# Where the squares of a residual are summed: eight products on TensorE, or VectorE's sums and one product

## The chip, the cores and the metric

One core of one Trainium2 chip runs the whole kernel. The metric is device time in microseconds (us), the median of three runs. Lower is better.

## The reference

A decoder trunk of two layers over 512 positions and 1024 features, in float32. Layer 0 is a Conformer convolution module, layer 1 differential attention with 8 heads; each ends with a gated ConvFFN. The part in question is the join of the attention's output projection and the second ConvFFN:

```python
x = x + (o.reshape(b, s, N_HEADS * V_DIM) @ w_o[j])
# conv_ffn(x, norm_g, w_in, dw_w, dw_b, w_out)
h = x * lax.rsqrt(jnp.mean(x * x, axis=-1, keepdims=True) + EPS) * norm_g
u = causal_depthwise_conv(h @ w_in, dw_w, dw_b)     # width 3
gate, up = u[..., :D_FF], u[..., D_FF:]             # D_FF = 2816
x = x + (jax.nn.silu(gate) * up) @ w_out
```

## The kernel before

The residual `x` lies transposed in SBUF, as `KT` = 8 tiles of 128 features by 512 positions. The weights come in one stream, cut into units of 128 x 2048 floats (1 MB), through a ring of two slots. Every product is made in three passes: a weight or an activation is split into `hi` (ScalarE writes it rounded) and `lo` (VectorE subtracts `hi` from the original), and TensorE adds hi x hi, hi x lo and lo x hi. A weight unit makes two output tiles (two PSUM banks), 8 k-steps each, so it is 48 matmuls. `tiles` counts finished output tiles, `w_lo_done` units whose `lo` half is ready, `banks_free` units whose banks may be written; TensorE's `begin(n)` waits for the last two to reach n + 1.

All engines run in program order, and they meet only through such semaphores. Each engine's program is written out by hand, so the order of work on one engine is the order of its code.

The normalisation of the ConvFFN is put off: TensorE multiplies the unnormalised `x * gain` (`xg_hi`, `xg_lo`) with the weights, and VectorE multiplies each result tile by `rs` = 1/rms afterwards. `rs` needs the sum of the squares over all 1024 features: over the 8 tiles and then over the partitions. The sum over the partitions is a product with a matrix of ones into bank `NORM`. ScalarE takes the root of it (`ms`, in `mean_square`), VectorE the reciprocal (`inverse_root`, `rs`).

At the join (`projection_end` on ScalarE and VectorE):

- TensorE ends the output projection tile by tile: four tiles of one k-step, then three of one k-step (`WO_LAST`), then one of three k-steps, which waits until the residual tile 2 has been read out of its bank.
- VectorE adds each tile to `x` (L1169), makes `xg_lo` of the tile before it (L910), and between them makes the rest of the `lo` half of the first FFN unit (`split_rest(0)`, L1161, three of eight k-steps; the first five, `PART`, were made during attention, L1245). `split_rest(1)`, the same for the second unit, comes last.
- ScalarE makes `xg_hi` (L632) and the square (`sq`, a ring of two tiles, L635). A square waits for its slot, and so for the product that read the slot.
- TensorE takes each square with a product of its own, `square_add` (L1421): ones times the square, added up in bank `NORM` over the eight. Two stand before the seventh tile of the projection, two behind the eighth, and four inside the first unit of the FFN (`SQUARE_AT`).
- `banks_free` goes up by one behind each pair of residual tiles, so the first FFN unit waits for tile 5, though its banks 0 and 1 held tiles 0 and 1.

Call the units of the second ConvFFN unit 0, unit 1, unit 2. In `ffn`, VectorE waits for `rs`, and then works unit by unit: `unit(0, 0)` multiplies the two tiles of unit 0 by `rs` (L1196), adds the taps of the convolution (L1203, L1206) on top of ScalarE's tap (L771), multiplies with the silu (L1210) and makes `act_lo` (L1212). Then `unit(0, 1)` begins on unit 1: its first tile times `rs`, and behind that the `lo` half of the weights of unit 2 (L894). This is the first split of unit 2, and TensorE's unit 2 waits for it.

Of the kernel before, what the change touches and what calls it, by code (L numbers as in the profile page):

```python
# [24 lines left out]
F32 = mybir.dt.float32  # L25
# [122 lines left out]
    FILL.setdefault(10 + 10 * n // (4 * HELD), []).append(("held",) + divmod(n, HELD))  # L148
ENDING = [("held", m, HELD) for m in range(4)] + [("last", m, k) for m in range(3) for k in (PART, PART + 1)]
FILL.update({LEAD: ENDING[0:2], LEAD + 1: ENDING[2:3], LEAD + 3: ENDING[3:7], LEAD + 5: ENDING[7:10]})  # L150
SQUARE_AT = {0: 4, 2: 5, 4: 6, 5: 7}
FIRST_PIECES = [0, 2, 1, 3]
PART_ADDED = {3: 0, 5: 1, 8: 2, 10: 3}
LETTER = {"A": 0, "B": 1, "C": 2}
# [44 lines left out]
def trunk(nc, x_t, stream, params, lambdas, out_t):  # L199
    with ExitStack() as ctx:  # L200
# [3 lines left out]
        def sem(name):  # L204
            return ctx.enter_context(nc.semaphore(name))
# [5 lines left out]
        def put(name, at, shape, dtype=F32):  # L211

            size = 2 if dtype == BF16 else 4
            end = at + -(-math.prod(shape[1:]) * size // 64) * 64
            return nc.alloc_sbuf_tensor_at(name, shape, dtype, offset=at)[(slice(None),) * len(shape)], end
# [53 lines left out]
        UP = SEQ + FTAPS - 1  # L269
        ffn_u, at = put("ffn_u", own_area, [P, 4, UP])  # L270
        ffn_t, at = put("ffn_t", at, [P, 4, SEQ])

        CP = SEQ + TAPS - 1
        conv_u, at = put("conv_u", conv_area, [P, KT, CP])
# [133 lines left out]
        oT_l = sem("oT_l")  # L408
        part_done = sem("part_done")
        w_hi_first = sem("w_hi_first")  # L410
        part_added = sem("part_added")
        out_s = sem("out_s")

# [189 lines left out]
        def _(act):  # L603
# [25 lines left out]
            def xg_tile(stage, k, square=True):  # L629

                scale = p(gains[stage][0], gains[stage][1] + k) if gains[stage] else 1.0
                act.activation(xg_hi[:, k, :], x[:, k, :], ACT.Copy, scale=scale).then_inc(xg_hi_done, 1)  # L632
                if square:
                    act.wait_ge(sq_added, SQ[stage] + k + 1)
                    act.activation(sq[:, k % 2, :], x[:, k, :], ACT.Square).then_inc(sq_done, 1)  # L635
# [108 lines left out]
            def projection_end():  # L744
                for k in range(KT):
                    act.wait_ge(x_new, SQ["ffn1"] - KT + k + 1)
                    if k == 0:
                        act.wait_ge(tiles, TILE0 + 2 * FIRST["wo"] + 2)
                    xg_tile("ffn1", k)
                    if k == 2:  # L750
                        split_rest(0)
                split_rest(1)
# [134 lines left out]
        def _(dve):  # L887
# [271 lines left out]
            def split_rest(j):  # L1159
                dve.wait_ge(w_hi_done, FIRST["in", 1, 0] + j + 1)  # L1160
                dve.tensor_tensor(w_lo[:, j, PART * 2 * P:SLOT], w_raw[:, j, PART * 2 * P:SLOT],  # L1161
                                  w_hi[:, j, PART * 2 * P:SLOT].bitcast(F32), sub).then_inc(w_lo_done, 1)

            def projection_end():
                dve.wait_ge(part_added, 4)
                for k in range(KT):
                    dve.wait_ge(tiles, TILE0 + 2 * FIRST["wo"] + k + 1)
                    b = bank[k if k < 4 else WO_LAST[k - 4]][:, :]
                    dve.tensor_tensor(x[:, k, :], b, x[:, k, :], ALU.add).then_inc(x_new, 1)  # L1169
                    if k:  # L1170
                        xg_lo_tile("ffn1", k - 1)
                    if k % 2:
                        dve.wait_ge(x_new, SQ["ffn1"] - KT + k + 1)
                        dve.sem_inc(banks_free, 1)
                    if k == 3:
                        split_rest(0)
                xg_lo_tile("ffn1", KT - 1)
                split_rest(1)

            def ffn(layer, next_stage):  # L1180
# [45 lines left out]
            def dense(g, q):  # L1226
                if g == GROUPS:
                    if q == 2:
                        split_weights(FIRST["wo"] + 1, 1)
                    if q in PART_ADDED:  # L1230
                        tile = PART_ADDED[q]
                        dve.wait_ge(part_done, tile + 1)
                        dve.tensor_tensor(x[:, 4 + tile, :], bank[tile][:, :], x[:, 4 + tile, :], ALU.add).then_inc(part_added, 1)
                    if q in (6, 7, 11, 12):
                        j, half = divmod((6, 7, 11, 12).index(q), 2)
                        cols = slice(half * SLOT // 2, (half + 1) * SLOT // 2)
                        dve.wait_ge(w_hi_done, FIRST["wo"] + RING + j + 1)
                        got = dve.tensor_tensor(wo_lo[:, j, cols], w_raw[:, j, cols], wo_hi[:, j, cols].bitcast(F32), sub)
                        if half == 1:
                            got.then_inc(w_lo_done, 1)  # L1240
                    if q in (16, 21):
                        j = (16, 21).index(q)
                        cols = slice(0, PART * 2 * P)
                        dve.wait_ge(w_hi_first, j + 1)
                        own.mark(dve.tensor_tensor(w_lo[:, j, cols], w_raw[:, j, cols], w_hi[:, j, cols].bitcast(F32), sub))  # L1245
                    return
                n = FIRST["kqv"] + 3 * g + q // 8
                if n + 1 == FIRST["wo"]:
# [126 lines left out]
        def _(pe):  # L1375
# [11 lines left out]
                pe.wait_ge(w_lo_done, n + 1)  # L1387
                pe.wait_ge(banks_free, n + 1)

            def unit(n, j, hi, lo, count, late=0, ready=None, between=None, at=None, begun=False, each=None):  # L1390


                if begun:
                    pe.wait_ge(w_first_lo, 1)
                else:
                    begin(n)
                early = count - late
                order = [(m, k) for m in range(2) for k in range(early)]
                if late <= 2:
                    order += [(m, k) for m in range(2) for k in range(early, count)]  # L1400
                else:
                    order += [(m, k) for k in range(early, count) for m in range(2)]
                for m, k in order:
                    if ready and m == 0:
                        ready(k)
                    got = passes(bank[2 * j + m][:, :], j, m, k, hi, lo, 0, count - 1)
                    if k == count - 1:
                        got.then_inc(tiles, 1)
                    if between and (m, k) == (0, at):
                        between()  # L1410
                    if each and m == 0:
                        each(k)

            def square_sum(stage_n):
                pe.wait_ge(sq_added, 2 + KT * (stage_n + 1))
                pe.matmul(bank[NORM][:, :], ones[:, :], sq_sum, start=True, stop=True).then_inc(norm_mm, 1)

            def square_add(k):

                pe.wait_ge(sq_done, SQ["ffn1"] + k + 1)  # L1420
                pe.matmul(bank[NORM][:, :], ones[:, :], sq[:, k % 2, :], start=(k == 0), stop=(k == KT - 1),  # L1421
                          skip_group_check=True).then_inc(norm_mm if k == KT - 1 else sq_added, 1)

            def xg_ready(stage):
                return lambda k: pe.wait_ge(xg_lo_done, XG[stage] + k + 1)
# [7 lines left out]
            def first_ready(k):  # L1433
                if k == KT // 2:
                    begin(0)
                xg_ready("conv")(k)

            unit(0, 0, xg_hi, xg_lo, KT, 4, first_ready, begun=True)
            unit(1, 1, xg_hi, xg_lo, KT, between=lambda: square_sum(0), at=1)
            with pe.Fori(1, KT // 2) as i:  # L1440
# [50 lines left out]
            def ffn(layer):  # L1491
                hi, lo = xg_hi, xg_lo
                for c, count in enumerate(CHUNKS):
                    n0 = FIRST["in", layer, c]
                    i0 = 0
                    if c == 0:
                        if layer == 0:
                            unit(n0, 0, hi, lo, KT, 2, xg_ready("ffn0"), lambda: square_sum(1), KT - 3)
                        else:
                            unit(n0, 0, hi, lo, KT, 2, xg_ready("ffn1"), each=lambda k: k in SQUARE_AT and square_add(SQUARE_AT[k]))  # L1500
                        unit(n0 + 1, 1, hi, lo, KT)
                        i0 = 1
                    with pe.Fori(i0, count // 2) as i:
                        for j in range(2):
                            unit(n0 + 2 * i + j, j, hi, lo, KT)
                    a0 = 2 + KT + layer * FT + sum(CHUNKS[:c])
                    residual_units(FIRST["out", layer, c], act_hi, act_lo, count, 2, lambda k: pe.wait_ge(a_lo_done, a0 + k + 1))

            ffn(0)

# [134 lines left out]
            for tile in range(4):  # L1645
                passes(bank[tile][:, :], tile // 2, tile % 2, KT - 1, act_hi, act_lo, 0, KT - 1, wo_hi, wo_lo).then_inc(tiles, 1)
            for m in range(3):
                if m == 2:
                    square_add(0)
                    square_add(1)  # L1650
                passes(bank[WO_LAST[m]][:, :], m // 2, m % 2, KT - 1, act_hi, act_lo, PART, KT - 1).then_inc(tiles, 1)
            pe.wait_ge(x_new, SQ["ffn1"] - KT + 3)
            for k in range(PART, KT):
                got = passes(bank[WO_LAST[3]][:, :], 1, 1, k, act_hi, act_lo, PART, KT - 1)
            got.then_inc(tiles, 1)
            square_add(2)
            square_add(3)
            ffn(1)


# [61 lines left out]
```

## Time and profile before

| | before |
|---|---|
| median of 3 runs | 1203.21 us (1203.08 to 1204.93) |
| the profiled execution, its own time | 1204.0 us |
| its span, first to last instruction | 1202.2 us |
| mean granted TensorE clock | 0.989 of full |
| TensorE busy | 1172.7 us |
| VectorE busy | 795.7 us |
| ScalarE busy | 558.6 us |
| residual's squares on TensorE (L1421) | 829.6 to 842.9 us |

Times in the rows count from the start of the span. TensorE's matmuls overlap in their records: a record of a 512-column product lasts 0.39 us, while the next starts 0.23 us after it. So the cost of a matmul is read from start to start, and not from its duration.

### The profile page before, as it was taken

To read this page: it belongs to the slowest core of one execution; us is meant where nothing else is said; L and a number is where in the kernel's file an instruction comes from. 1 tells how busy PE (TensorE), PEld (TensorE's weight loads), DVE (VectorE), ACT (ScalarE), POOL (GpSimd) and SP (SyncE) were. 2 spreads that over 40 slices of the span, in tenths; PEclk is the share of its full clock that TensorE was granted. 3 is DMA by queue.
4 is the path that set the end of the run, shared out by engine and by line. 5 is a ranking of instruction groups with operands and counts; after the bars stand their busy time and mean duration, and the time that the engine had idled before them with its cause. 6 is when DMAs were issued, how large, how long until landed. Compare 5 with 4: busy or idle time off the path is not lost.

```text
span 1202.2 us, 16669 instructions
## 1 busy us (share of the span) xinstructions
PE 1172.7 (98%) x6134; PEld 994.6 (83%) x6134; DVE 795.7 (66%) x1098; ACT 558.6 (46%) x941; POOL 61.6 (5%) x77
## 2 busy tenths in 40 slices
PE   8998969999999999999999999999999999999998
PEld 7787948888888888887999999886888888888887
DVE  6999574676537663667567777876676457653763
ACT  6297864444214431344656656555444124421441
POOL 0000002000000000001212022200000000000000
PEclk9998969999999999999999999999999999999999
DMA  6897602233322333222321221221233322332222
GB/s 226 322 356 281 216 0 70 71 105 105 105 90 85 105 105 105 70 87 88 126 85 38 71 71 48 88 76 36 70 105 105 105 75 101 105 105 88 87 79 96
DMA packets 23239, 130.79 MB, mean 109 GB/s; under 512 B 2704, under 2 KB 2832, under 8 KB 12048
## 3 DMA queue, kind: packets, MB, share of 16 engines
q1 hardware_dynamic: 23184, 130.04, 31.7%
q8 instruction: 36, 0.59, 0.2%
q14 instruction: 19, 0.16, 0.0%
HBM read 124.74 MB, written 17.09 MB: 118 GB/s over the span
## 4 chain that ended last, share of the span: by engine, by line
PE 81%; DVE 10%; ACT 6%; issue 2%; DMA 0%; POOL 0%; SPq 0%; POOLq 0%; DVEq 0%; ACTq 0%
PE bank L1382 66%; PE bank L1544 8%; PE bank L1459 2%; DVE w_lo L894 1%; DVE conv_c L986 1%; ACT conv_c L698 1%; ACT u L682 1%; PE bank L1594 1%; PE bank L1578 1%; DVE conv_b L986 1%; DVE w_lo L902 1%; ACT w_hi L615 1%; ACT prob L856 1%; DVE small L1306 1%; PE bank L1421 1%
## 5 line engine op out<-in xcount | busy, mean ns | idle before, releaser
L1382 PE MATMUL bank<-xg_hi,w_hi 128*128 128x512 f32 x832 | 327.0, 393 | 1.8 <-DVE xg_lo L910 1.4
L1382 PE MATMUL bank<-xg_lo,w_hi 128*128 128x512 f32 x832 | 323.8, 389 | 0.0
L1382 PE MATMUL bank<-xg_hi,w_lo 128*128 128x512 f32 x832 | 323.8, 389 | 0.0
L615 ACT ACTIVATE w_hi<-w_raw 128x2048 fp32r<-128x2048 f32 x79 | 150.6, 1907 | 147.2 <-PE bank L1382 147.1
L894 DVE TENSOR_TENSOR w_lo<-w_raw,w_hi 128x2048 fp32r<-128x2048 f32 x79 | 182.7, 2313 | 32.6 <-ACT w_hi L615 32.6
L771 ACT ACTIVATE ffn_t<-ffn_u,par 128x512 f32<-128x512 f32 x88 | 71.9, 817 | 268.7 <-DVE ffn_u L1196 268.7
L1382 PEld LDWEIGHTS bank<-xg_hi,w_hi 128*128 128x128 f32 x832 | 156.2, 188 | 37.0 <-DVE xg_lo L910 1.9
L1382 PEld LDWEIGHTS bank<-xg_lo,w_hi 128*128 128x128 f32 x832 | 156.2, 188 | 33.4 <-issue 1.7
L1382 PEld LDWEIGHTS bank<-xg_hi,w_lo 128*128 128x128 f32 x832 | 156.2, 188 | 32.8
L1382 PE MATMUL bank<-act_hi,w_hi 128*128 128x512 f32 x448 | 177.1, 395 | 4.2 <-DVE act_lo L1126 4.0
L1382 PE MATMUL bank<-act_lo,w_hi 128*128 128x512 f32 x448 | 175.1, 391 | 0.0
L1382 PE MATMUL bank<-act_hi,w_lo 128*128 128x512 f32 x448 | 175.1, 391 | 0.0
L1544 PE MATMUL bank<-w_hi,xg_hi 128*128 128x256 f32 x384 | 112.9, 294 | 0.0
L1544 PE MATMUL bank<-w_hi,xg_lo 128*128 128x256 f32 x384 | 108.4, 282 | 0.0
L1544 PE MATMUL bank<-w_lo,xg_hi 128*128 128x256 f32 x384 | 108.4, 282 | 0.0
L1382 PEld LDWEIGHTS bank<-act_hi,w_hi 128*128 128x128 f32 x448 | 84.6, 189 | 25.2 <-issue 5.7
L1203 DVE SCALAR_TENSOR_TENSOR ffn_t<-ffn_u,par,ffn_t 128x512 f32<-128x512 f32 x88 | 65.9, 749 | 56.1 <-ACT ffn_t L771 56.1
L1382 PEld LDWEIGHTS bank<-act_hi,w_lo 128*128 128x128 f32 x448 | 84.5, 189 | 17.9
L1382 PEld LDWEIGHTS bank<-act_lo,w_hi 128*128 128x128 f32 x448 | 84.6, 189 | 17.3 <-issue 0.2
L1141 DVE TENSOR_TENSOR x<-bank,x 128x512 f32<-128x512 f32 x48 | 33.0, 689 | 91.9 <-PE bank L1382 91.9
L1196 DVE TENSOR_TENSOR ffn_u<-bank,rs 128x512 f32<-128x512 f32 x88 | 60.5, 688 | 41.7 <-PE bank L1382 41.4
L1206 DVE SCALAR_TENSOR_TENSOR ffn_t<-ffn_u,par,ffn_t 128x512 f32<-128x512 f32 x88 | 66.2, 752 | 12.5 <-DVE ffn_t L1203 12.2
(183 smaller groups left out, 1448.0 us busy)
## 6 DMA issues: line engine op xcount, KB each, us to landing
w_raw<-stream SPq DMA_DIRECT2D x87, 1024.0 KB, 4.9
band_rows<-band SPq DMA_DIRECT2D x20, 576.0 KB, 9.5
xg_band<-band_rows SPq DMA_DIRECT2D x11, 576.0 KB, 6.2
w_raw<-stream SPq DMA_DIRECT2D x8, 768.0 KB, 4.2
band_sb<-band_rows SPq DMA_DIRECT2D x6, 576.0 KB, 15.2
band<-band_sb SPq DMA_DIRECT2D x5, 624.0 KB, 10.3
x<-x_t SPq DMA_DIRECT2D x8, 256.0 KB, 6.2
out_t<-x SPq DMA_DIRECT2D x8, 256.0 KB, 2.0
```

The source lines that it names most:

```text
L615: act.activation(w_hi[:, j, :], w_raw[:, j, :], ACT.Copy).then_inc(w_hi_done, 1)
L682: got = act.activation(u2[r * CH:(r + 1) * CH, n + g, 0:at.shape[-1]], at, ACT.Copy)
L771: act.activation(ffn_t[:, 2 * j + s, :], ffn_u[:, 2 * j + s, FTAPS - 1:UP], ACT.Identity, bias=p("ffn_dw_b", at + t), scale=p("ffn_dw_w", ...
L894: dve.tensor_tensor(w_lo[:, j, :], w_raw[:, j, :], w_hi[:, j, :].bitcast(F32), sub).then_inc(w_lo_done, 1)
L986: last[which] = own.mark(dve.scalar_tensor_tensor(out=chain, in0=src, scalar=w, in1=chain, op0=ALU.mult, op1=ALU.add))
L1141: new = dve.tensor_tensor(x[:, k, :], b, x[:, k, :], ALU.add)
L1196: dve.tensor_tensor(u[:, FTAPS - 1:UP], bank[2 * j + s][:, :], rs, ALU.mult).then_inc(u_done, 1)
L1203: own.wait(own.mark(dve.scalar_tensor_tensor(out=v, in0=u[:, 1:1 + SEQ], scalar=p("ffn_dw_w", w + 1), in1=v, op0=ALU.mult, op1=ALU.add)))
L1206: dve.scalar_tensor_tensor(out=v, in0=u[:, 0:SEQ], scalar=p("ffn_dw_w", w), in1=v, op0=ALU.mult, op1=ALU.add).then_inc(taps_done, 1)
L1382: got = pe.matmul(out, weights(w, j, k, m), v[:, k, :], start=(k == first and s == 0), stop=(k == last and s == 2), skip_group_check=True)
L1459: got = pe.matmul(bank[CONV[n % len(CONV)]][:, 0:PHASE_SEQ], band_home(n)[:, o * P:(o + 1) * P], u2[:, n, o:o + PHASE_SEQ], start=o == 0, ...
L1544: got = pe.matmul(out, v[:, k, b * P:(b + 1) * P], w[:, j, k * 2 * P:(k + 1) * 2 * P], start=(k == 0 and s == 0 and (g, at) != (0, 2)), st ...
```

## The change

Three edits, all at the join of the projection and the second ConvFFN:

1. The eight products of `square_add` are gone. ScalarE writes the eight squares into a buffer with a place for each (`sq_all`), without waiting. VectorE adds them: the first sum (tiles 0 and 1) behind residual tile 3, the six others behind the last `xg_lo` and ahead of `split_rest(1)`. TensorE multiplies the sum by ones once (`square_sum(3)`), after the second k-step of unit 1.
2. `banks_free` goes up by three behind residual tile 1 and by one behind tile 7. Unit 0 of the FFN waits for tile 1, unit 1 for tile 7.
3. Unit 0 begins when the first five k-steps of its `lo` weights are there (a new semaphore, `w_lo_first`); the wait for the rest of them moves to its k-step 5 (`residual_ready`).

```diff
-SQUARE_AT = {0: 4, 2: 5, 4: 6, 5: 7}
+        sq_all, at = put("sq_all", at, [P, KT, SEQ])
...
# ScalarE, projection_end
-                    xg_tile("ffn1", k)
+                    xg_tile("ffn1", k, square=False)
+                    act.activation(sq_all[:, k, :], x[:, k, :], ACT.Square).then_inc(sq_done, 1)
...
# VectorE
+            def add_residual_square(k):
+                at = SQ["ffn1"]
+                dve.wait_ge(sq_done, at + k + 1)
+                if k > 1:
+                    dve.wait_ge(sq_added, 2 + at + k)
+                dve.tensor_tensor(sq_sum, sq_sum if k > 1 else sq_all[:, 0, :], sq_all[:, k, :],
+                                  ALU.add).then_inc(sq_added, 2 if k == 1 else 1)
...
-                    if k % 2:
+                    if k in (1, KT - 1):
                         dve.wait_ge(x_new, SQ["ffn1"] - KT + k + 1)
-                        dve.sem_inc(banks_free, 1)
+                        dve.sem_inc(banks_free, 3 if k == 1 else 1)
                     if k == 3:
+                        add_residual_square(1)
                         split_rest(0)
                 xg_lo_tile("ffn1", KT - 1)
+                for k in range(2, KT):
+                    add_residual_square(k)
                 split_rest(1)
...
# TensorE, ffn(1)
-                            unit(n0, 0, hi, lo, KT, 2, xg_ready("ffn1"), each=lambda k: k in SQUARE_AT and square_add(SQUARE_AT[k]))
-                        unit(n0 + 1, 1, hi, lo, KT)
+                            pe.wait_ge(w_lo_first, 1)
+                            pe.wait_ge(banks_free, n0 + 1)
+                            unit(n0, 0, hi, lo, KT, 2, residual_ready, begun=True)
+                        unit(n0 + 1, 1, hi, lo, KT, between=(lambda: square_sum(3)) if layer else None, at=1)
...
+            def residual_ready(k):
+                if k == PART:
+                    pe.wait_ge(w_lo_done, FIRST["in", 1, 0] + 1)
+                xg_ready("ffn1")(k)
...
# TensorE, end of the projection
-                if m == 2:
-                    square_add(0)
-                    square_add(1)
...
-            square_add(2)
-            square_add(3)
             ffn(1)
```

## Rows read from the trace of the kernel before

**Rows 1.** The page: busy time of the engine, share of the span, instructions.
```profile
PE 1172.7 (98%) x6134; PEld 994.6 (83%) x6134; DVE 795.7 (66%) x1098; ACT 558.6 (46%) x941; POOL 61.6 (5%) x77
```

**Rows 2.** Chain that ended last, in order of time (start, us, line): its longest link.
```profile
843.53 328.51 PE bank L1382 x1449
```

**Rows 3.** Line L1421: duration ns min/median/max, first and last start, forms.
```profile
L1421 PE MATMUL bank<-sq,ones x16: 590/591/595, 829.6 to 842.9; 128*128 128x512 f32 x16
```

**Rows 4.** Timeline of TensorE, 825 to 862 us: start us, us, line, operation.
```profile
829.55 1.88 PE L1421 MATMUL bank<-sq,ones 128*128 128x512 f32 x4
...
831.97 0.40 PE L1382 MATMUL bank<-act_hi,w_hi 128*128 128x512 f32 x1
...
842.51 1.02 PE L1421 MATMUL bank<-sq,ones 128*128 128x512 f32 x2
...
850.22 0.39 PE L1382 MATMUL bank<-xg_hi,w_hi 128*128 128x512 f32 x1
...
861.10 0.40 PE L1382 MATMUL bank<-xg_hi,w_hi 128*128 128x512 f32 x1
```

**Rows 5.** Timeline of VectorE, 830 to 861 us; idle before and releaser in brackets.
```profile
830.44 0.74 DVE L910 SCALAR_TENSOR_TENSOR xg_lo<-x,par,xg_hi 128x512 fp32r<-128x512 f32 x1
832.01 0.96 DVE L1161 TENSOR_TENSOR w_lo<-w_raw,w_hi 128x768 fp32r<-128x768 f32 x1 [0.83 <-ACT w_hi L742]
...
833.48 0.74 DVE L910 SCALAR_TENSOR_TENSOR xg_lo<-x,par,xg_hi 128x512 fp32r<-128x512 f32 x1
...
834.74 0.74 DVE L910 SCALAR_TENSOR_TENSOR xg_lo<-x,par,xg_hi 128x512 fp32r<-128x512 f32 x1
...
838.79 0.75 DVE L910 SCALAR_TENSOR_TENSOR xg_lo<-x,par,xg_hi 128x512 fp32r<-128x512 f32 x1 [0.41 <-ACT xg_hi L632]
...
844.37 3.35 DVE L953 RECIPROCAL rs<-ms 128x512 f32<-128x512 f32 x1 [2.24 <-ACT ms L641]
849.13 0.69 DVE L1196 TENSOR_TENSOR ffn_u<-bank,rs 128x512 f32<-128x512 f32 x1 [1.41 <-PE bank L1382]
...
858.57 2.28 DVE L894 TENSOR_TENSOR w_lo<-w_raw,w_hi 128x2048 fp32r<-128x2048 f32 x1
```

**Rows 6.** Groups of VectorE instructions, 849 to 861 us, shapes apart: the idle time before.
```profile
L1203 DVE SCALAR_TENSOR_TENSOR ffn_t<-ffn_u,par,ffn_t 128x512 f32<-128x512 f32 x3 | 2.3, 750 | 2.3 <-ACT ffn_t L771 2.3
...
L1212 DVE TENSOR_TENSOR act_lo<-ffn_t,act_hi 128x512 fp32r<-128x512 f32 x1 | 0.7, 694 | 0.8 <-ACT act_hi L778 0.8
```

**Rows 7.** Timeline of VectorE near 126 us: two sums, the second on the first's result.
```profile
125.86 0.69 DVE L1069 TENSOR_TENSOR sq_sum<-conv_c 128x512 f32<-128x512 f32 x1
126.58 0.69 DVE L1070 TENSOR_TENSOR sq_sum<-sq_sum,conv_c 128x512 f32<-128x512 f32 x1
```

**Rows 8.** Timeline of ScalarE, 831 to 844 us.
```profile
831.15 0.83 ACT L742 ACTIVATE w_hi<-w_raw 128x768 fp32r<-128x768 f32 x1
...
843.57 0.69 ACT L641 ACTIVATE ms<-bank,small 128x512 f32<-128x512 f32 x1 [0.93 <-PE bank L1421]
```

**Rows 9.** Windows of 1 us: busy of PE, PEld, DVE, ACT, POOL, granted clock, DMA.
```profile
110.00:111.00 1.00, 0.00 (x0) 0.00 (x0) 1.00 (x2) 0.98 (x3) 0.00 (x0) 0.91 1.04 429
117.00:118.00 1.00, 1.00 (x8) 1.00 (x8) 1.00 (x3) 0.56 (x2) 0.00 (x0) 0.68 0.00 0
155.00:156.00 1.00, 0.00 (x0) 0.00 (x0) 0.00 (x0) 0.96 (x3) 0.00 (x0) 0.60 0.00 0
175.00:176.00 1.00, 1.00 (x5) 0.79 (x4) 1.00 (x3) 0.62 (x2) 0.00 (x0) 0.66 0.00 0
```

**Rows 10.** Timeline of TensorE at three resumptions of work, 111 to 175 us.
```profile
111.75 9.08 PE L1459 MATMUL bank<-u,w_raw 128*128 128x128 f32 x54 [5.87 <-ACT conv_c L698]
...
156.93 1.86 PE L1448 MATMUL bank<-ones,sum_sq 128*128 128x1 f32 x8 [7.11 <-DVE sum_sq L1064]
...
171.76 0.77 PE L1382 MATMUL bank<-act_hi,w_hi 128*128 128x512 f32 x1 [3.97 <-DVE act_lo L1126]
...
174.46 0.63 PE L1382 MATMUL bank<-act_hi,w_hi 128*128 128x512 f32 x1
```

More of the change, by code:

```diff
@@ L410, in trunk @@
         w_hi_first = sem("w_hi_first")
+        w_lo_first = sem("w_lo_first")
         part_added = sem("part_added")
@@ L1244, in dense @@
                         dve.wait_ge(w_hi_first, j + 1)
-                        own.mark(dve.tensor_tensor(w_lo[:, j, cols], w_raw[:, j, cols], w_hi[:, j, cols].bitcast(F32), sub))
+                        dve.tensor_tensor(w_lo[:, j, cols], w_raw[:, j, cols], w_hi[:, j, cols].bitcast(F32),
+                                          sub).then_inc(w_lo_first, 1)
                     return
@@ L1388, in begin, with unit @@
                 pe.wait_ge(banks_free, n + 1)
[L1390 to L1395, printed above, removed]
+            def unit(n, j, hi, lo, count, late=0, ready=None, between=None, at=None, begun=False):
+                if not begun:
                     begin(n)
@@ L1410, in unit @@
                         between()
-                    if each and m == 0:
-                        each(k)
             def square_sum(stage_n):
@@ L1416, in square_sum @@
                 pe.matmul(bank[NORM][:, :], ones[:, :], sq_sum, start=True, stop=True).then_inc(norm_mm, 1)
[L1418 to L1422, printed above, removed]
             def xg_ready(stage):
@@ L1436, in first_ready @@
                 xg_ready("conv")(k)
+            pe.wait_ge(w_first_lo, 1)
             unit(0, 0, xg_hi, xg_lo, KT, 4, first_ready, begun=True)
```

## The prediction

> **What bounds the kernel now.** I read the busy table first. TensorE works for 98% of the span [rows 1], so the first question is how much matmul time the change takes away. Then I followed the chain of work that ended last. Its longest link begins at 843.53 us and is nothing but matmuls of the one helper line, 328.51 us without a wait [rows 2]. Whatever shifts TensorE at the join, and is still there when this run of matmuls begins, therefore reaches the end one for one. But a saving ahead of it is only kept if everything else that TensorE needs there also comes earlier. So the third view is the timeline of the three engines at the join, and in it I look for the next thing that TensorE waits for once it is ahead.
>
> **What is taken from TensorE.** The sixteen records of L1421 are the eight products with the squares, two records each [rows 3]. Their cost is read from starts: the first two products begin at 829.55, the tile behind them (k-step 7 of the seventh tile, three matmuls of 0.23, 0.70 in all) follows, and the eighth tile begins at 831.97 [rows 4]. So two products take 831.97 - 829.55 - 0.70 = 1.72 us, one 0.86 us. Eight go and one comes: 6.0 us less TensorE work.
>
> **What TensorE would meet next.** Unit 1 begins at 850.22 and unit 2 at 861.10 [rows 4]: 10.88 us for 48 matmuls, 0.227 us each, and no gap. But unit 2 may not begin before VectorE has written the `lo` half of its weights. That instruction begins at 858.57 and takes 2.28 us: it ends at 860.85 [rows 5], only 0.25 us before unit 2 begins. Unit 2 was almost waiting already.
>
> What does this split hang on? On VectorE it stands behind the whole of unit 0's convolution and unit 1's first tile, and these begin with the first product by `rs`, at 849.13 [rows 5]. From there to the end of the split are 11.72 us. VectorE's idle time in this stretch is 2.3 us in front of L1203 and 0.8 us in front of L1212, both released by ScalarE [rows 6]: no wait for TensorE is in it. So the 11.72 us stand, wherever TensorE is. The product at 849.13 itself waited 1.41 us for a tile of unit 0, while the reciprocal had ended at 844.37 + 3.35 = 847.72 [rows 5]. If TensorE is ahead this wait goes, and `rs` is what comes last. So the time of unit 2 is: end of the reciprocal + 11.72 us. The question becomes whether `rs` comes sooner or later than 849.13.
>
> **VectorE, walked through.** `xg_lo` of tile 2 begins at 830.44 [rows 5]. A pair of residual sum and `xg_lo` repeats every 1.26 us (833.48 to 834.74), of which 0.60 is the sum and 0.66 the `xg_lo`. The new first sum of squares starts at 831.1 and ends its slot at 831.7. The sum that hangs on its forerunner's result goes at 0.72 us (125.86 to 126.58) [rows 7]; one that doesn't, at 0.60. `split_rest(0)` began at 832.01, released by ScalarE, whose `w_hi` ended at 831.15 + 0.83 = 831.98 [rows 8]. As ScalarE no longer waits for a slot of the ring, I take 831.7; the other end is 832.0. The first `xg_lo` behind it came 1.47 us after its start (832.01 to 833.48): 833.2. The next come at 834.4, 835.7 and 837.0, and the last 0.9 us later, as ScalarE's `xg_hi` of tile 7 must be waited for: 837.9, done with its slot at 838.5. Before, it began at 838.79 [rows 5]. Now six sums: 5 x 0.72 + 0.60 = 4.2 us, to 842.7. `split_rest(1)` adds 0.96: 843.7. The squares themselves are there: ScalarE makes one per 0.6 us right behind each `xg_hi`, the last near 838.4.
>
> **TensorE, walked through.** The two products ahead of the seventh tile are gone, so the eighth tile begins at 831.97 - 1.72 = 830.25. Its nine matmuls end at 832.3, and unit 0 begins there: its banks are free since tile 1, its first five k-steps of `lo` weights have long been made. K-step 5 needs `xg_lo` of tile 5, which ends at 835.7 + 0.75 = 836.5; without it the step would begin at 832.3 + 15 x 0.227 = 835.7. So unit 0 takes 10.9 + 0.8 us and ends near 844.05. `split_rest(1)` at 843.7 is just ahead, so VectorE's six sums are hidden behind unit 0, with 0.35 us to spare. If a sum took 0.1 us more, that cover would be gone and every further 0.1 us a sum would cost 0.6 us.
>
> The one product stands behind two k-steps of unit 1: 844.05 + 1.36 = 845.4. The last product before began at 842.51 [rows 4] and the root at 843.57 [rows 8], 1.06 us later; the reciprocal 0.80 us after the root, at 844.37, and took 3.35 [rows 5]. Now: root 846.5, reciprocal 847.3, its end 850.7. **`rs` was done at 847.72 and is done at 850.7**: eight small products in the shade of the data have become one at the end of a queue. The first product by `rs` goes from 849.13 to 850.7, 1.55 us later. The split ends at 850.7 + 11.7 = 862.4, and unit 2 begins at 862.45 instead of 861.10: **+1.35 us**. TensorE has finished unit 1 at 844.05 + 10.88 + 0.86 = 855.8 and stands idle for 6.65 us. The 6.0 us of products are there again, as a wait. Edits 2 and 3, which let unit 0 begin early, only lengthen the wait. They cost nothing and bring nothing, since unit 0 must wait for `xg_lo` anyway. ScalarE (table loads, root) has room. The DMA of unit 2 hangs on `split_rest(0)`, which is not later.
>
> **The clock.** An idle TensorE loses its clock in this trace. After 5.87 us without work (to 111.75 [rows 10]) the granted clock had fallen: 0.91 in the window 110 to 111, which at two levels, 1.0 and 0.5 (2.4 and 1.2 GHz), means that it fell at 110.8, 4.9 us after the work ended at 105.88. It came back at 117.6 (0.68 in the window 117 to 118), 5.9 us after work resumed [rows 9, 10]. After 7.11 us without work (149.82 to 156.93) it fell at 155.2, 5.4 us on; it stayed at half through the thin work that followed, and after work resumed at 171.76 it rose at 175.7, 3.9 us on [rows 9, 10]. The new gap of 6.65 us lies between these two. At half clock six matmuls took 2.70 us (171.76 to 174.46), 0.45 each against 0.227 [rows 10]; a microsecond at half clock loses 0.47 to 0.5. So the fall costs 1.8 us (3.9 us at half) to 2.8 us (5.9 us). I take the middle, 2.3 us; the lower bound if it doesn't fall is 0. It isn't made good by anything, as TensorE sets the end from there on: unit 3's weights come from VectorE, which has moved with TensorE by about the same time, and a slower unit 2 gives it more room.
>
> The Trainium skill, "TensorE: Matmul & The Clock Gate", Part 1, says that the throttled clock is the default state and that activity lifts it. By that rule the saved work, turned into idle time, costs clock as well; a sum of matmuls at full speed alone would give -6.0 us. The traces' two long gaps agree. The same part says that how many matmuls run slow differs between runs of one kernel; no run here shows this so far.
>
> **Sum.** +1.35 (unit 2 begins later) + 2.3 (clock) = +3.65 us. The profiled execution took 1204.0 us (span 1202.2), so its like would take 1207.7, with a span of 1205.9. It stands 0.8 us above the median of 1203.2, so the median becomes 1206.9. Bounds of this case: 1.35 + 1.8 - 0.5 and 1.35 + 2.8 + 0.5 (half a microsecond for the walk): 1205.8 to 1207.9.
>
> **Rivals.**
> - *The clock holds.* Same walk, but the fall does not come before 862.45, as it falls somewhere after the work ends and 6.65 us may be short. For it: only two gaps are at hand. Against it: both had fallen by 5.4 us. Time: 1203.2 + 1.35 = 1204.6, within 0.2%. Chance 0.17.
> - *The saving is kept.* TensorE doesn't wait at unit 2, and unit 1's earlier end, 855.8 against 861.10, reaches the end: 1203.2 - 5.3 = 1197.9. It needs the split of unit 2 to end 5 us sooner. It decides where `rs` plus the stretch ends by 858.7 (-2.4 us). But the stretch has just 3.1 us of idle to give, and all of it hangs on ScalarE's taps, which don't change [rows 6]. Chance 0.07, for a dependence that I misread.
> - *The sums are late.* If VectorE's sums run slower than 0.72 us, or wait for squares, `split_rest(1)` passes 844.05, unit 1 begins late, and with it the product and `rs`. A further microsecond on the six is 0.65 us here: 1207.6; two are 1208.6. Against it: the row of dependent sums. Chance 0.08.
>
> The forecast keeps 0.68. A measurement of this kernel tells 0.2% (2.4 us) from no change: slower 0.68 + 0.08 = 0.76, same 0.17, faster 0.07. The range goes down to 1204.0 to take in the held clock, and up to 1208.6.
>
> **What the profile after would show.** No L1421; one product of ones near 845.4; the reciprocal near 847.3; the first L1196 behind it at once, without a wait for TensorE; a TensorE gap of 6 to 7 us ahead of unit 2, released by L894; a granted clock of 0.5 at its end and for 4 to 6 us behind it. If the gap is under 3 us, my chain is wrong; if it is there and the clock stays at 1.0, only the clock term is.

## The result, and the profile after

| | before | changed |
|---|---|---|
| median of 7 runs | 1203.21 us (1202.85 to 1204.93) | 1207.62 us (1206.98 to 1209.73) |
| ratio, 95% interval | | 1.0034 (1.0024 to 1.0044) |
| the profiled execution, its own time | 1204.0 us | 1209.73 us |
| its span | 1202.2 us | 1207.5 us |
| time less span, median of the runs | 1.80 us | 2.19 us |

The change made the kernel slower by 0.34%, 4.4 us. TensorE works less than before and waits more. From the page after (busy table, then the costliest group; its last columns are busy, mean ns of one, idle before it):

```profile
PE 1170.1 (97%) x6120; PEld 993.4 (82%) x6120; DVE 799.9 (66%) x1105; ACT 558.7 (46%) x941; POOL 61.7 (5%) x77
...
L1397 PE MATMUL bank<-xg_hi,w_hi 128*128 128x512 f32 x832 | 327.5, 394 | 10.0 <-DVE w_lo L896 6.8
```

TensorE is busy for 2.6 us less than before [rows 1], and not for the 6.0 us of the prediction. Part of the difference is that matmuls at half clock take longer, behind the gap and in the first 20 us (both below). The cause of the idle time is named: the split that writes the `lo` weights (L896, which was L894).

The timeline of TensorE at the join, after. It answers to [rows 4]:

```profile
833.31 0.39 PE L1397 MATMUL bank<-xg_hi,w_hi 128*128 128x512 f32 x1
...
845.21 0.41 PE L1397 MATMUL bank<-xg_hi,w_hi 128*128 128x512 f32 x1
...
846.62 1.02 PE L1427 MATMUL bank<-sq_sum,ones 128*128 128x512 f32 x2
847.08 0.80 PE L1397 MATMUL bank<-xg_hi,w_hi 128*128 128x512 f32 x1
...
856.80 0.39 PE L1397 MATMUL bank<-xg_hi,w_lo 128*128 128x512 f32 x1
863.63 0.79 PE L1397 MATMUL bank<-xg_hi,w_hi 128*128 128x512 f32 x1 [6.44 <-DVE w_lo L896]
...
865.07 0.63 PE L1397 MATMUL bank<-xg_hi,w_hi 128*128 128x512 f32 x1
```

Unit 0 begins at 833.31, unit 1 at 845.21, the product of ones at 846.62, behind two k-steps. Unit 1's last matmul ends at 857.19, and then there is nothing for 6.44 us. Unit 2's first three matmuls take 1.44 us (863.63 to 865.07), where three at full speed take 0.69.

VectorE, after, and the root on ScalarE. They answer to [rows 5] and [rows 8]:

```profile
827.46 1.30 DVE L1180 TENSOR_TENSOR x<-bank,x 128x512 f32<-128x512 f32 x2 [1.35 <-PE bank L1397]
...
832.14 0.68 DVE L1172 TENSOR_TENSOR sq_sum<-sq_all 128x512 f32<-128x512 f32 x1
...
839.53 4.67 DVE L1172 TENSOR_TENSOR sq_sum<-sq_sum,sq_all 128x512 f32<-128x512 f32 x6
844.12 0.95 DVE L1163 TENSOR_TENSOR w_lo<-w_raw,w_hi 128x768 fp32r<-128x768 f32 x1
...
848.47 3.35 DVE L955 RECIPROCAL rs<-ms 128x512 f32<-128x512 f32 x1 [3.38 <-ACT ms L642]
851.86 0.69 DVE L1210 TENSOR_TENSOR ffn_u<-bank,rs 128x512 f32<-128x512 f32 x1
...
861.29 2.28 DVE L896 TENSOR_TENSOR w_lo<-w_raw,w_hi 128x2048 fp32r<-128x2048 f32 x1
```

```profile
838.73 0.62 ACT L751 ACTIVATE sq_all<-x 128x512 f32<-128x512 f32 x1
...
847.68 0.69 ACT L642 ACTIVATE ms<-bank,small 128x512 f32<-128x512 f32 x1 [6.08 <-PE bank L1427]
```

The reader is to see three things. The six sums take 4.6 us (839.53 to 844.12), and the `lo` half of unit 1 is done at 845.07, before TensorE's 845.21: they are covered. The root waits for the product, not for the sums: the square of tile 7 is there at 839.35, the last sum at 844.20 (839.53 + 4.67), the product begins at 846.62 and the root at 847.68. And the first product by `rs` follows the reciprocal at once (851.86), with no wait for TensorE in front of it; the split of unit 2 ends 11.71 us later, at 863.57, and TensorE begins at 863.63.

Windows of 1 us, after (TensorE's clock is the third number from the end of each row):

```profile
859.00:860.00 1.00, 0.00 (x0) 0.00 (x0) 0.29 (x1) 0.89 (x2) 0.00 (x0) 0.64 0.00 0
860.00:861.00 1.00, 0.00 (x0) 0.00 (x0) 0.92 (x2) 0.05 (x1) 0.00 (x0) 0.50 0.00 0
868.00:869.00 1.00, 1.00 (x4) 0.75 (x3) 0.95 (x2) 1.00 (x1) 0.00 (x0) 0.50 0.03 8
869.00:870.00 1.00, 1.00 (x5) 0.81 (x4) 0.21 (x1) 0.63 (x2) 0.00 (x0) 0.74 0.00 0
```

The clock fell at 859.28 (0.64 over the window, from 1.0 to 0.5) and came back at 869.52 (0.74), 5.9 us after work resumed.

The chain that ended last, after (start, us), against [rows 2]:

```profile
861.37 2.21 DVE w_lo L896
...
863.63 340.78 PE bank L1397 x1488
```

**Where the 5.3 us of the two spans went.** The two executions already differ ahead of the change. The first residual sum of the join begins at 827.46 in this one and 1.04 us earlier before:

```profile
826.42 1.30 DVE L1169 TENSOR_TENSOR x<-bank,x 128x512 f32<-128x512 f32 x2 [1.36 <-PE bank L1382]
```

None of the work that the change moves lies ahead of that sum. What differs there is the clock in the first 20 us (the first row is of the kernel before, the second of the changed one):

```profile
0.00:20.00 20.00, 16.16 (x72) 14.06 (x72) 12.60 (x19) 13.55 (x19) 2.28 (x13) 1.00 0.78 286
0.00:20.00 20.00, 14.83 (x63) 12.44 (x64) 12.20 (x18) 13.54 (x19) 2.29 (x13) 0.91 0.77 286
```

The mean clock there is 1.00 before and 0.91 in this execution, about 3.6 us at half clock. It goes by the execution, not by the kernel: of the twelve profiles of this case four show such a fall, with the first residual sum at 827.0 to 828.2 (one of them is the kernel before with forty tiny instructions, experiment 10), and eight don't, with that sum at 825.6 to 826.4 (one of them is the changed kernel itself, experiment 5).

So I measure from that sum. Unit 2 began 34.68 us behind it (861.10 - 826.42) and now 36.17 us (863.63 - 827.46): +1.49 us. From there to the last instruction of the chain it was 1199.10 - 861.10 = 338.00 us and now 1204.43 - 863.63 = 340.80: +2.80 us. With the 1.04 us ahead of the join, that is the whole 5.3.

### The profile page after: what moved, and what is told of

It reads as the page before. It is cut to its first block, busy times and chain, and to the rows that moved or that the text cites. A ratio compares the mean times of both kernels' runs of the same rounds, so it can differ in the third digit from the quotient of the medians.

```text
span 1207.5 us, 16654 instructions
## 1 busy us (share of the span) xinstructions
PE 1170.1 (97%) x6120; PEld 993.4 (82%) x6120; DVE 799.9 (66%) x1105; ACT 558.7 (46%) x941; POOL 61.7 (5%) x77
## 4 chain that ended last, share of the span: by engine, by line
PE 80%; DVE 11%; ACT 6%; issue 1%; DMA 1%; POOL 0%; SPq 0%; ACTq 0%; POOLq 0%; DVEq 0%
PE bank L1397 66%; PE bank L1557 8%; PE bank L1465 2%; DVE w_lo L896 2%; DVE conv_c L988 1%; ACT conv_c L699 1%; ACT u L683 1%; PE bank L1607 1%; PE bank L1591 1%; DVE conv_b L988 1%; DVE w_lo L904 1%; ACT w_hi L616 1%; ACT prob L858 1%; DVE small L1321 1%; DVE dT_lo L1313 1%
## 5 line engine op out<-in xcount | busy, mean ns | idle before, releaser
L896 DVE TENSOR_TENSOR w_lo<-w_raw,w_hi 128x2048 fp32r<-128x2048 f32 x79 | 182.7, 2312 | 32.3 <-ACT w_hi L616 32.3
```

Of the source, the lines that this page charges most:

```text
L896: dve.tensor_tensor(w_lo[:, j, :], w_raw[:, j, :], w_hi[:, j, :].bitcast(F32), sub).then_inc(w_lo_done, 1)
```

## The experiments

Each run is measured in the same way. A is the start of the first residual sum, B of the first product by `rs`, C of unit 2, D of the last instruction of the chain, each read from the run's own profiled execution. The medians and ratios are over all runs of each kernel, against runs of the kernel before on the same chip (medians 1203.71, 1203.5 and 1203.47 us in the three sets).

| run | B - A | C - A | D - C | D - A | median, us | ratio (95%) |
|---|---|---|---|---|---|---|
| before | 22.71 | 34.68 | 338.00 | 372.68 | 1203.21 | |
| changed | 24.40 | 36.17 | 340.80 | 376.97 | 1207.62 | 1.0034 (1.0024 to 1.0044) |
| changed, once more | 24.40 | 36.16 | 340.50 | 376.66 | 1208.2 | 1.0037 (1.0024 to 1.0051) |
| product ahead | 22.98 | 34.74 | 339.95 | 374.69 | 1206.02 | 1.0019 (1.0010 to 1.0028) |
| filler in the gap | 24.40 | 36.16 | 338.12 | 374.28 | 1206.91 | 1.0021 (1.0012 to 1.0030) |
| product ahead and filler | 22.97 | 34.75 | 338.11 | 372.86 | 1204.19 | 1.0005 (0.9996 to 1.0014) |
| edits 2 and 3 alone | 22.71 | 34.69 | 337.96 | 372.65 | 1203.37 | 0.9993 (0.9984 to 1.0003) |
| six sums left out | 24.34 | 36.11 | 340.96 | 377.07 | 1208.22 | 1.0040 (1.0026 to 1.0054) |
| sums on GpSimd | 23.07 | 34.84 | 338.11 | 372.95 | 1203.46 | 0.9993 (0.9984 to 1.0002) |
| squares shared | 19.75 | 31.72 | 337.98 | 369.70 | 1200.94 | 0.9977 (0.9968 to 0.9986) |

**1. The product ahead of unit 1.** The changed kernel, with the one product two k-steps earlier in TensorE's queue:

```diff
-                        unit(n0 + 1, 1, hi, lo, KT, between=(lambda: square_sum(3)) if layer else None, at=1)
+                        if layer:
+                            square_sum(3)
+                        unit(n0 + 1, 1, hi, lo, KT)
```

> The changed kernel with one edit: the product of ones stands ahead of unit 1 instead of behind its second k-step. My theory (the product's place in TensorE's queue sets rs, and rs plus 11.7 us of VectorE sets unit 2): the product is 1.36 us earlier, unit 2 begins 1.4 us earlier than in the changed kernel, the gap shrinks from 6.4 to about 5.1 us. If the clock still falls: 1207.6 - 1.4 = 1206.2 us; if it holds in the shorter gap: about 1203.4. Rival (the six sums on VectorE are what is late, through split_rest(1)): nothing moves, 1207.6.

Measured: 1206.02 us. The place of the product decides. Two k-steps earlier in the queue moved `rs` by 1.42 us (B - A from 24.40 to 22.98) and unit 2 by 1.43. The gap is 5.07 us, and the clock still fell. TensorE's timeline and the windows:

```profile
860.47 0.80 PE L1397 MATMUL bank<-xg_hi,w_hi 128*128 128x512 f32 x1 [5.06 <-DVE w_lo L896]
```

```profile
857.00:858.00 1.00, 0.00 (x0) 0.00 (x0) 1.00 (x2) 0.00 (x0) 0.00 (x0) 0.79 0.00 0
864.00:865.00 1.00, 1.00 (x5) 0.78 (x4) 0.96 (x2) 1.00 (x2) 0.00 (x0) 0.79 0.84 352
```

It fell at 857.6 and came back at 864.4, 3.95 us after work resumed, and D - C is 1.95 us over that of before.

**2. Filler in the gap.** The changed kernel, with matmuls that nobody needs where TensorE idled:

```diff
                         unit(n0 + 1, 1, hi, lo, KT, between=(lambda: square_sum(3)) if layer else None, at=1)
+                        if layer:
+                            for _ in range(27):
+                                pe.matmul(bank[5][:, :], xg_hi[:, 0, 0:P], xg_hi[:, 0, :], start=True, stop=True)
```

> The changed kernel with 27 extra matmuls (xg_hi times xg_hi into bank 5, which nobody reads) between unit 1 and unit 2, 27 x 0.227 = 6.1 us in a gap of 6.4 us. My theory (of the loss, 1.5 us is the later start of unit 2 and about 2.8 us is half clock behind the gap): unit 2 starts at the same time, the clock stays at 1.0, and the time is 1207.6 - 2.8 = 1204.8 us. Rival (the clock is no part of it, the whole loss is the later start and other waits): 1207.6.

Unit 2 begins at the same place (C - A 36.16), with 0.32 us of idle time before it, and the clock stays at full speed on both sides:

```profile
863.57 0.50 PE L1397 MATMUL bank<-xg_hi,w_hi 128*128 128x512 f32 x1 [0.32 <-DVE w_lo L896]
```

```profile
859.00:860.00 1.00, 1.00 (x6) 0.83 (x5) 0.23 (x1) 0.89 (x2) 0.00 (x0) 1.00 0.00 0
860.00:862.00 2.00, 2.00 (x11) 1.65 (x10) 1.98 (x3) 0.36 (x1) 0.00 (x0) 1.00 0.00 0
864.00:865.00 1.00, 1.00 (x6) 0.83 (x5) 0.96 (x3) 0.00 (x0) 0.00 (x0) 1.00 0.83 131
```

D - C is 338.12, that of before. Doing useless work took 2.7 us off the rest of the kernel (340.80 to 338.12; 2.4 us by the second profile of the changed kernel, 340.50). The median (1206.91) is 2.1 us above the 1204.8 that I expected, though. In the profiled execution the 1.6 us that D - A keeps over the kernel before is what was expected; the others lie outside this stretch, 2.2 to 3.3 us outside the span instead of 1.8 (median 2.46), and ahead of the join (A at 827.41, with the early fall of the clock that the first profile of the changed kernel has). Six of the eleven runs have a mean clock of 0.987 of full speed and spans of 1204.4 us or more, the other five a higher clock and 1203.6 us or less. So the early fall is probably behind part of the excess in the median too; only the profiled run has a trace that shows it.

**3. Both cures at once.** Experiment 1, and behind unit 1 the filler loop of experiment 2 with 21 matmuls.

> The changed kernel with both cures of the first batch: the product ahead of unit 1, and 21 extra matmuls (4.8 us) into a bank that nobody reads in the gap of 5.1 us ahead of unit 2. My theory (the loss is the product's place, 1.4 us, plus half clock behind the gap, 2 to 2.8 us, and nothing else): unit 2 begins as in the kernel before, the clock holds, and the time is that of the kernel before within 0.5 us, in spite of 21 useless matmuls. Rival (something else of the change costs too): 1 us or more above the kernel before.

Measured: 1204.19 us, and D - A 372.86 us against 372.68. Nothing of the loss at the join is left: it was the product's place and the clock. The 0.7 us between the medians, within its interval of no change, has 0.4 us outside the span (below).

**4. Edits 2 and 3 alone.** The kernel before, its eight products kept:

```diff
-                    if k % 2:
+                    if k in (1, KT - 1):
                         dve.wait_ge(x_new, SQ["ffn1"] - KT + k + 1)
-                        dve.sem_inc(banks_free, 1)
+                        dve.sem_inc(banks_free, 3 if k == 1 else 1)
...
-                            unit(n0, 0, hi, lo, KT, 2, xg_ready("ffn1"), each=lambda k: k in SQUARE_AT and square_add(SQUARE_AT[k]))
+                            pe.wait_ge(w_lo_first, 1)
+                            pe.wait_ge(banks_free, n0 + 1)
+                            unit(n0, 0, hi, lo, KT, 2, residual_ready, begun=True, each=lambda k: k in SQUARE_AT and square_add(SQUARE_AT[k]))
...
```

> The kernel before with edits 2 and 3 alone: banks freed at tile 1 and tile 7, unit 0 begun on the first five k-steps of lo weights; the eight products of squares on TensorE stay. My theory (these edits cost nothing and bring nothing): 1203.2 us within 0.3, with the gap ahead of unit 2 at most a few tenths. Rival (the early start of unit 0 is itself what costs): 1205 or more. Rival (it is a gain that the other edit hides): below 1202.5.

Measured: 1203.37 us, D - A 0.03 us off. These edits bring nothing and cost nothing.

**5. The changed kernel again**, as the control of experiments 3, 6 and 8, which ran beside it.

> The changed kernel itself, as the control of the three beside it on the same chip: 3.5 to 4.5 us over the kernel before. Every theory expects that.

1208.2 us, 4.7 over the kernel before. C - A repeats to 0.01 us. D - C repeats less well: 340.50 and 340.80. The clock came back 5.2 us after work resumed here, and 5.9 there.

**6. The six sums left out.** The product is then over two tiles' squares; its place stays:

```diff
-                for k in range(2, KT):
-                    add_residual_square(k)
+                dve.wait_ge(sq_done, SQ["ffn1"] + KT)
+                dve.sem_inc(sq_added, KT - 2)
```

> The changed kernel with the six sums behind the last xg_lo left out, so that the product is over the squares of tiles 0 and 1 alone; everything else stands, the product behind the second k-step of unit 1 too. My theory (the six sums, 4.6 us on VectorE, are hidden behind TensorE's unit 0; the product's place in the queue decides): the product comes at the same time, unit 2 begins at the same time, and the time is that of the changed kernel within 0.3 us. Rival (VectorE's sums are what makes rs late): rs comes up to 4 us earlier, and the loss is gone: 1203 or less.

Measured: 1208.22 us, as the control. VectorE has nothing to do from 839.87 on and waits 7.32 us, because the product comes no earlier. VectorE, and the product on TensorE:

```profile
838.89 0.96 DVE L1163 TENSOR_TENSOR w_lo<-w_raw,w_hi 128x768 fp32r<-128x768 f32 x1 [0.51 <-ACT w_hi L743]
...
847.18 3.35 DVE L955 RECIPROCAL rs<-ms 128x512 f32<-128x512 f32 x1 [7.32 <-ACT ms L642]
```

```profile
845.33 1.02 PE L1427 MATMUL bank<-sq_sum,ones 128*128 128x512 f32 x2
```

So the sums on VectorE were not what made `rs` late.

**7. The sums on GpSimd.** Seven sums of whole tiles on an engine that is idle here, the product inside unit 0:

```diff
+            at = SQ["ffn1"]
+            for k in range(1, KT):
+                pool.wait_ge(sq_done, at + k + 1)
+                if k > 1:
+                    pool.wait_ge(sq_added, 2 + at + k)
+                pool.tensor_tensor(sq_sum, sq_sum if k > 1 else sq_all[:, 0, :], sq_all[:, k, :],
+                                   ALU.add).then_inc(sq_added, 2 if k == 1 else 1)
...
-                            unit(n0, 0, hi, lo, KT, 2, residual_ready, begun=True)
-                        unit(n0 + 1, 1, hi, lo, KT, between=(lambda: square_sum(3)) if layer else None, at=1)
+                            unit(n0, 0, hi, lo, KT, 2, residual_ready, lambda: square_sum(3), (1, 3), begun=True)
+                        unit(n0 + 1, 1, hi, lo, KT)
```

> The changed kernel with the seven sums of squares on GpSimd, beside VectorE, and the one product inside unit 0 (behind the fourth k-step of its second tile). My theory: seven sums of 1.3 us keep up with the squares and end near 841.0 (in the time of the changed kernel's trace), the product follows near 841.2, rs is done near 846.4 instead of 851.8, the first product by rs waits for a tile instead, near 846.5, unit 2 begins near 858.4 (863.6 in the changed kernel), the gap is about 1.4 us and the clock holds. Time 1207.6 - 5.2 - 2.8 = 1199.6, faster than the kernel before by 3.6 us. Rival (the 11.7 us chain does not set unit 2, or GpSimd slows VectorE): 1203 or more.

Measured: 1203.46 us, the time of the kernel before; 3.6 us of gain expected, none got. This one I misjudged. VectorE's timeline shows why:

```profile
829.93 1.21 DVE L919 SCALAR_TENSOR_TENSOR xg_lo<-x,par,xg_hi 128x512 fp32r<-128x512 f32 x1
831.06 2.05 DVE L1170 TENSOR_TENSOR w_lo<-w_raw,w_hi 128x768 fp32r<-128x768 f32 x1
833.03 0.68 DVE L1187 TENSOR_TENSOR x<-bank,x 128x512 f32<-128x512 f32 x1
833.63 1.18 DVE L919 SCALAR_TENSOR_TENSOR xg_lo<-x,par,xg_hi 128x512 fp32r<-128x512 f32 x1
```

GpSimd's own timeline, its second and third sum and its last:

```profile
830.73 3.52 POOL L606 TENSOR_TENSOR sq_sum<-sq_sum,sq_all 128x512 f32<-128x512 f32 x2
...
840.56 1.28 POOL L606 TENSOR_TENSOR sq_sum<-sq_sum,sq_all 128x512 f32<-128x512 f32 x1 [0.42 <-ACT sq_all L758]
```

The `xg_lo` that took 0.74 us take 1.2 and more beside a sum of GpSimd, and `split_rest(0)` 2.05 in place of 0.95. All of these read two operands from SBUF. The residual sum (L1187) has one of its operands in PSUM and still takes 0.68. GpSimd was summing beside each of the long ones. The Trainium skill, "SBUF — State Buffer", "SBUF: two separate sides", has the rule: an instruction of VectorE with two SBUF inputs and one of GpSimd that reads SBUF take the same ports under an exclusive lock, and the later one is blocked. The trace agrees: `split_rest(0)` begins at 831.06, inside GpSimd's second sum, and takes 1.1 us more, and the second and third sums take 3.52 us together, where the last takes 1.28. Both engines lose.

The late `xg_lo` then held TensorE in unit 0. TensorE, and the clock:

```profile
834.86 0.50 PE L1401 MATMUL bank<-xg_hi,w_hi 128*128 128x512 f32 x1 [0.90 <-DVE xg_lo L919]
...
836.95 0.50 PE L1401 MATMUL bank<-xg_hi,w_hi 128*128 128x512 f32 x1 [1.12 <-DVE xg_lo L919]
...
838.75 0.76 PE L1401 MATMUL bank<-xg_hi,w_hi 128*128 128x512 f32 x1 [0.84 <-DVE xg_lo L919]
...
843.74 1.02 PE L1431 MATMUL bank<-sq_sum,ones 128*128 128x512 f32 x2
```

```profile
838.00:839.00 1.00, 0.25 (x1) 0.28 (x2) 1.00 (x2) 0.77 (x2) 0.20 (x2) 0.74 0.00 0
839.00:842.00 3.00, 3.00 (x8) 2.32 (x9) 3.00 (x3) 2.74 (x4) 2.42 (x2) 0.52 0.00 0
```

Three waits of 0.90, 1.12 and 0.84 us, with some matmuls between them, and the clock went to half at 838.5 and came back at 841.9. The product came at 843.74, 17.83 us behind A, against 19.16 (846.62 - 827.46) in the changed kernel; 13.7 was expected.

**8. The squares shared.** The kernel is the changed one with another division of the work. `rs` and TensorE's tile of unit 0 must come early together, since the first product by `rs` needs both. VectorE sums tiles 0 to 4, TensorE takes 5, 6 and 7 and then that sum, all inside unit 0:

```diff
+SUMMED = 5
+PRODUCT_AT = {(0, 4): 5, (0, 5): 6, (1, 0): 7, (1, 1): None}
...
-                for k in range(2, KT):
+                for k in range(2, SUMMED):
                     add_residual_square(k)
...
+                    if each and (m, k) in PRODUCT_AT:
+                        each(PRODUCT_AT[m, k])
...
+            def square_product(k):
+                if k is None:
+                    pe.wait_ge(sq_added, 2 + SQ["ffn1"] + SUMMED)
+                    pe.matmul(bank[NORM][:, :], ones[:, :], sq_sum, start=False, stop=True,
+                              skip_group_check=True).then_inc(norm_mm, 1)
+                else:
+                    pe.wait_ge(sq_done, SQ["ffn1"] + k + 1)
+                    pe.matmul(bank[NORM][:, :], ones[:, :], sq_all[:, k, :], start=(k == SUMMED), stop=False,
+                              skip_group_check=True)
...
-                            unit(n0, 0, hi, lo, KT, 2, residual_ready, begun=True)
-                        unit(n0 + 1, 1, hi, lo, KT, between=(lambda: square_sum(3)) if layer else None, at=1)
+                            unit(n0, 0, hi, lo, KT, 2, residual_ready, begun=True, each=square_product)
+                        unit(n0 + 1, 1, hi, lo, KT)
```

> The squares shared between the engines: VectorE sums tiles 0 to 4 (one sum behind tile 3, three behind the last xg_lo), TensorE takes the squares of tiles 5, 6 and 7 with products of their own inside unit 0, and the sum of the others with a fourth, behind the second k-step of unit 0's second tile; edits 2 and 3 and the buffer of eight squares as in the changed kernel. My theory (rs and TensorE's queue must both come earlier, as the first product by rs waits for the later of the two): by the changed kernel's times the last product stands at 841.8, rs is done at 847.0, the tile of unit 0 at 846.9; unit 1 ends at 858.95 and unit 2 begins there, with no gap: 3.2 us earlier than in the kernel before, so about 3 us (0.25%) faster than it. Rival (VectorE's 11.7 us between rs and the split of unit 2 isn't the bound, or the products delay unit 0 more than reckoned): at or above the kernel before.

Measured: 1200.94 us, 0.23% faster than the kernel before (interval 0.14% to 0.32%) and faster than the changed one. The first, third and fourth of the four products, and VectorE:

```profile
836.62 1.02 PE L1440 MATMUL bank<-sq_all,ones 128*128 128x512 f32 x2
...
839.73 1.02 PE L1440 MATMUL bank<-sq_all,ones 128*128 128x512 f32 x2
...
841.42 1.13 PE L1436 MATMUL bank<-sq_sum,ones 128*128 128x512 f32 x2
```

```profile
827.02 1.30 DVE L1182 TENSOR_TENSOR x<-bank,x 128x512 f32<-128x512 f32 x2 [1.35 <-PE bank L1399]
...
839.09 2.28 DVE L1174 TENSOR_TENSOR sq_sum<-sq_sum,sq_all 128x512 f32<-128x512 f32 x3
...
843.37 3.35 DVE L957 RECIPROCAL rs<-ms 128x512 f32<-128x512 f32 x1 [1.12 <-ACT ms L644]
846.77 0.69 DVE L1212 TENSOR_TENSOR ffn_u<-bank,rs 128x512 f32<-128x512 f32 x1
...
856.21 2.28 DVE L898 TENSOR_TENSOR w_lo<-w_raw,w_hi 128x2048 fp32r<-128x2048 f32 x1
```

The first product by `rs` comes 19.75 us behind A, 2.96 us sooner than before, and its split ends at 858.49. Unit 2 begins at 858.74 (C - A 31.72), without a gap in front of it and again 0.25 us behind the split. In the chain TensorE runs for 327 us from 842.54 on without a wait:

```profile
842.54 327.11 PE bank L1399 x1443
```

D - A is 2.98 us shorter, where 3.2 was expected.

**9 and 10. What lies outside the span.** The time less the span is 1.80 us for the kernel before and 2.19 for the changed one. By kernel (medians): edits 2 and 3 alone 1.78, sums on GpSimd 1.79, six sums left out 1.77; product ahead 2.21, both cures 2.18, shared 2.18. So it looked as if the number of VectorE's instructions counted (1098 and 1099 in the low ones, 1102 and 1105 in the high). The 27 filler matmuls of experiment 2 go beyond that (median 2.46). I added small ones to the kernel before:

```diff
                 own.wait(own.mark(dve.memset(ffn_u[:, :, 0:FTAPS - 1], 0.0)))
+                if layer:
+                    for i in range(6):
+                        dve.memset(kq_sq[:, 0, i:i + 1], 0.0)
```

> The kernel before with six more VectorE instructions (each sets one column that nobody reads, behind the memset that opens the second FFN, where VectorE waits for the root anyway). The question is the 0.4 us that lie outside the span: the time minus the span is 1.80 us in the kernel before and 2.19 in the changed one, 1.77 with the six sums left out and 2.18 with three of them. Theory: it goes by the number of instructions in VectorE's program: 2.2 us here, with a span as before. Rival (it goes by what the sums do, or by another engine's program): 1.8 us.

> As the run before, with forty such instructions. If the number of VectorE's instructions counts in proportion, time minus span is 2 us more or above (4 us in all); if a step is crossed once, 2.2 us; if VectorE's program has nothing to do with it, 1.8 us.

Six gave 1.97 to 2.07 us, forty 1.73 to 1.83. The medians were 1204.04 and 1203.43 us, no change that could be told. So instructions on VectorE alone can move this remainder (1.74 to 1.87 in the 15 runs of the kernel before beside them), but not in proportion to their number, and not by one step. What it is stays open. It is 0.4 us of the 4.4.

## Why the prediction was right

- *What TensorE meets next.* Right, and the step that carried everything. The split of unit 2 ended 0.25 us before need; the saved work in front of it could not be kept. The stretch from the first product by `rs` to the end of the split is 11.71 us after, predicted 11.72.
- *VectorE's walk.* The six sums were put at 4.2 us and take 4.6: each hangs on the one before, and they go at 0.80 us, not at the 0.72 of [rows 7]; why is not shown. The `lo` half of unit 1 was to be done 0.35 us ahead of TensorE and was 0.14 us ahead. The extra 0.4 us alone would have used up the cover. It held because unit 0 ended 0.12 us later than reckoned and by the rounding of the steps, which is luck. Without the sums nothing changes (experiment 6).
- *`rs` is later.* Predicted +1.55 us for the first product by `rs`, measured +1.69 (24.40 - 22.71), by the product's place (experiment 1).
- *Unit 2 begins later.* Predicted +1.35, measured +1.49. The idle time: 6.65 predicted, 6.44 measured.
- *The clock.* Predicted 1.8 to 2.8 us, 2.3 taken; measured 2.80 and 2.50 in two profiles of the changed kernel and 2.96 with the six sums left out. Experiment 2 shows that it is the clock: with the gap filled, D - C is that of the kernel before. My middle was low; the values lie at the upper end of the range or just above it.
- *Edits 2 and 3.* Nothing, as predicted (experiment 4).
- *Left out of the sum.* The 0.4 us outside the span. The terms as measured, 1.49, 2.50 to 2.80 and 0.4 us, add up to 4.4 to 4.7; the medians rose by 4.4 and 4.7. The forecast of 3.65 is low in each of the three. Without the 0.4 us it stands against 3.5 to 4.3 (the medians of the changed kernel's spans are 1205.4 and 1206.0 us, those of the kernel before beside the experiments 1201.9 and 1201.7).
- *The rivals.* The clock did not hold, not even in a gap of 5.07 us. The saving was not kept. The late sums were excluded by experiment 6. The signs named for the profile after are there: a gap of 6.44 us, released by the split, no wait for TensorE ahead of the first product by `rs`, and half clock for 5.9 us behind the gap.

## What to carry to other kernels

Work taken off the busiest engine is only worth what its next dependence allows. Look for the instruction of another engine that ended just before the saved stretch's successor began: here it ended 0.25 us ahead, so at most 0.25 us was to be had from TensorE's work alone. A reduction that gathers many small products into one at the end makes the result late, if the small ones ran while their inputs arrived; sharing it, so that the last input and the sum are ready together, gave 2.98 us at the join. And if TensorE idles for some microseconds (5.1 to 6.4 here), the bill is the gap and, behind it, about half of the time for which the clock stays low after work resumes.

## What the runs showed of the hardware

- After TensorE's work ended, the clock fell 4.9 and 5.4 us on in the long gaps of the kernel before [rows 9, 10], 2.1 us on in the changed kernel, 4.8 in its second profile (0.58 in the window 860 to 861, work ended at 855.32), 2.2 with the product ahead and 2.3 with the sums left out. The 2.1 and the 4.8 us are two executions of one kernel.
- It came back 3.95, 5.2, 5.9 and 6.2 us after work resumed, and cost 1.95, 2.50, 2.80 and 2.96 us: 0.47 to 0.49 us for each at half clock, as predicted. The Trainium skill, "TensorE: Matmul & The Clock Gate", Part 1, says that the count of slow matmuls differs between runs of one kernel. These runs agree: 5.9 and 5.2 us at half clock behind the same gap in two profiles of the changed kernel.
- It also fell without a long gap, behind waits of 0.90, 1.12 and 0.84 us (experiment 7). In the first 20 us of the changed kernel it fell 0.9 us after a wait of 1.99 us had ended; in the second profile of the same kernel it held behind a wait of 2.19 us at the same place.
- Sums on GpSimd stretched VectorE's instructions with two operands from SBUF from 0.74 to as much as 1.56 us, and from 0.95 to 2.05; the residual sum, with one operand in PSUM, stayed at 0.68.
